# Chunked scan with states at tile borders, block-wise neighbourhood attention, and a gather that skips padding rows

### Which function is being tuned?

```
s_nb = einsum('brqhd,brkhd->bhrqk', qg, k_blk) * scale
s_nb = where(mask, s_nb + bias, NEG_INF)          # mask: 16 columns of 64
p = softmax(concatenate([s_nb, s_cx], axis=-1), axis=-1)
```

### What was edited?

1. **Neighbourhood.** A query tile is now 8 rows by 16 columns (`blocks`), so that only 2 or 3 of the 4 column blocks are keys. Two heads (e = 0, 1, in partitions 0 to 63 and 64 to 127) go in one iteration: 24 instead of 48. The bias is added in PSUM in place, ACT reads its exponent's input from PSUM, the second head's division is POOL's, the outputs' copy is ACT's, and POOL adds the masks to the bias per tile. Transposes go through one bank in chunks of 4. ModLinear writes Q and K in the new order and POOL a copy of H in it (`HB`) for V.
2. **StepSizes, Scan.** Sums run only inside a tile of 128 (11 matmuls instead of 34). Scan keeps a state at each tile border (4 for each direction), multiplies C by it (`off`), and makes decays only for the 4 diagonal 128 by 128 blocks of both directions.
3. **Experts.** `m.list` holds 1024 (`NONE`) for padding rows, and the gather has a bound.

```diff
 class Neighbourhood(Stage):
...
+        for i in range(n + 3):
+            if 2 <= i < n + 2:
+                turn(i - 2, 0)
+            if i >= 3:
+                out(i - 3, 0)
+            if 2 <= i < n + 2:
+                turn(i - 2, 1)
             if i + 1 < n:
                 scores(i + 1)
-            if i >= 2:
-                out(i - 2)
-            if 1 <= i <= n:
-                turn(i - 1)
+            if 2 <= i < n + 2:
+                turn(i - 2, 2)
+            if i >= 3:
+                out(i - 3, 1)
...
+    def blocks(q):
+        return (max(q - 1, 0), min(q + 2, LTT)) if q < LTT else (0, 0)
...
+            for e in range(2):
+                a = act.activation(self.p[:, i % 3, e, 0:self.tiles(q) * P], self.scores_of(i, e), ACT.Exp,
+                                   bias=st[:, e:e + 1], accum_out=st[:, 2 + e:3 + e])
...
 class Scan(Stage):
...
+                for t in range(LTT):
+                    a = act.activation(self.E[:, r, d, t * P:(t + 1) * P], k.ps[:, bank, t * P:(t + 1) * P], ACT.Relu,
+                                       bias=self.sums[:, t, d, r:r + 1], scale=-1.0)
+            a.then_inc(k.sig("sums_capped").sem, 1)
+            act.wait_ge(k.sig("sums_capped").sem, self.capped + r + 1)
+            act.activation(self.E[:, r], self.E[:, r], ACT.Exp, scale=-1.0).then_inc(k.sig("exp_ready").sem, 1)
...
+        pool.wait_ge(k.sig("x_tiles_taken").sem, self.xt_tak + 3)
+        for d in range(2):
+            a = pool.tensor_tensor(self.xdt[:, d].rearrange("p t (h c) -> p t h c", h=4),
...
+        decay(0)
+        state(1)
+        state(2)
+        decay(1)
+        state(3)
+        off(0)
+        off(1)
+        decay(2)
+        off(2)
+        off(3)
+        decay(3)
...
 class Experts(Stage):
...
             pool.indirect_dma_start(m.x_rows[:, p, :], None, self.h_rows,
-                                    bass.IndirectOffsetOnAxis(ap=m.col[:, p:p + 1], axis=0))\
+                                    bass.IndirectOffsetOnAxis(ap=m.col[:, p:p + 1], axis=0),
+                                    bounds_check=T - 1, oob_is_err=False)\
```

More of the change, by code:

```diff
@@ new lines, in blocks, with width, tiles, keys @@
+    def blocks(q):
+        return (max(q - 1, 0), min(q + 2, LTT)) if q < LTT else (0, 0)
+    @classmethod
+    def width(cls, q):
+        lo, hi = cls.blocks(q)
+        return (hi - lo) * P
+    @classmethod
+    def tiles(cls, q):
+        return cls.width(q) // P + 2
+    def keys(self, q, e):
+        window, context = list(range(*self.blocks(q))), [LTT, LTT + 1]
+        return window + context if e == 0 else context + window
+    def scores_of(self, i, e):
+        q = self.its[i][1]
+        w = self.width(q)
+        o = (i % 2) * 3 * 512
+        lo = (512 - w, 768)[e] if w else (512, 1024)[e]
+        return self.k.ps.rearrange("p a b -> p (a b)")[:, o + lo:o + lo + w + L]
@@ new lines, in gpsimd @@
+        load(0)
+        load(1)
+        pool.wait_ge(k.sig("stage_data").sem, self.data + 16)
+        for q in range(LTT):
+            mask(0, q)
+        for i, (hp, q) in enumerate(self.its):
+            pool.wait_ge(k.sig("recip_ready").sem, self.r_rdy + i + 1)
+            p = self.p[:, i % 3, 1, 0:self.tiles(q) * P]
+            pool.tensor_scalar(p, p, self.st[:, i % 8, 5:6], None, ALU.mult).then_inc(k.sig("second_probs_ready").sem, 1)
+            if q < LTT and hp < 3:
+                mask(hp + 1, q)
+            if q == LTT and hp + 2 < 4:
+                load(hp + 2)
@@ L1508, in scalar @@
         act.activation(self.e, self.e, ACT.Exp, scale=-1.0).then_inc(st.sem, 1)
+        act.wait_ge(st.sem, self.steps + 5)
+        act.activation(self.exps, self.raw, ACT.Exp).then_inc(k.sig("sum_exps").sem, 1)
     def vector(self, dve):
@@ L1602, in out @@
-        def out(r):
-            half = (r % 2) * 64
-            for t in range(NTT):
-                n = r * NTT + t
-                pe.wait_ge(k.sig("decayed_ready").sem, self.m_rdy + n + 1)
-                pe.matmul(k.ps[half:half + 64, 6 + r // 2, :], lhsT=self.xt[:, t, r * 64:(r + 1) * 64],
-                          rhs=self.M[:, t, :], start=t == 0, stop=t == NTT - 1)\
-                    .then_inc(k.sig("heads_ready").sem, 1)
-                if t == 3 and r < 3:
-                    spread(r + 1)
@@ new lines, in vector @@
+        decay(0)
[3 more added lines that the diff above has]
+        state(3)
+        off(0)
+        off(1)
+        decay(2)
+        off(2)
+        off(3)
+        decay(3)
+        for pair in range(2):
+            c = 2 * self.g + pair
+            dve.wait_ge(k.sig("heads_ready").sem, self.y_rdy + pair + 1)
+            dve.scalar_tensor_tensor(out=self.Y[:, c, :], in0=self.xs[pair][:, 0:T], scalar=k.vec("d_skip", c, c + 1),
+                                     in1=k.ps[:, (5, 0)[pair], :], op0=ALU.mult, op1=ALU.add)
@@ L2453, in constants @@
         put(name, m)
-    q = np.arange(P) % GRID_W
-    c0 = np.clip(q - 8, 0, GRID_W - 16)
-    kc = np.arange(GRID_W)
-    put("namask", np.where((kc[None] >= c0[:, None]) & (kc[None] < c0[:, None] + 16), 0.0, NEG))
+    q = np.arange(P)[:, None] % 16
+    masks = []
+    for block in range(LTT):
+        c0 = np.clip(16 * block + q - 8, 0, GRID_W - 16)
+        for near in range(*Neighbourhood.blocks(block)):
+            kc = 16 * near + np.arange(P)[None, :] % 16
+            masks.append(np.where((kc >= c0) & (kc < c0 + 16), 0.0, NEG))
+    put("namask", np.concatenate(masks, 1))
     put("iota", np.concatenate([np.broadcast_to(j, (P, P)), r + P * np.arange(LTT)[None, :]], 1))
```

636 lines of the change are left out of this document (377 added, 259 removed).

### Where does the old version spend its time?

One profiled execution on the slowest core, in us unless ns is written; L12 is line 12 of the kernel. 1 busy time (PEld: TensorE's weight loads), 2 busy tenths in 40 slices (PEclk: granted clock), 3 DMA queues, 4 the chain that ended last, 5 costly groups with the idle time before them and its releaser, 6 DMA issues. The chain is left out here.

```text
span 5336.6 us, 37571 instructions
## 1 busy us (share of the span) xinstructions
PE 4601.7 (86%) x13404; PEld 2303.2 (43%) x13404; DVE 1373.5 (26%) x2472; ACT 904.6 (17%) x1691; POOL 290.3 (5%) x373
## 2 busy tenths in 40 slices
PE   6989799999789988979988886888889789988984
PEld 3445355555443433434434354333334444444442
DVE  1055333310311123043211245444410221111114
ACT  1023111100101011021101053233210111111110
POOL 0010100000100000000000031000000011111113
PEclk8989899999899998989999897888899899999996
DMA  5211311123131011212221060000112168888885
GB/s 222 95 39 55 114 51 51 50 77 137 63 119 41 32 37 43 76 51 75 73 69 52 31 256 32 16 24 20 36 59 71 52 240 320 318 311 312 310 317 215
DMA packets 138945, 608.52 MB, mean 114 GB/s; under 512 B 14464, under 2 KB 16512, under 8 KB 111952
## 3 DMA queue, kind: packets, MB, share of 16 engines
q1 hardware_dynamic: 103056, 472.02, 25.4%
q0 software_dynamic: 25696, 98.25, 5.1%
q10 hardware_dynamic: 10080, 36.70, 1.7%
HBM read 532.47 MB, written 74.45 MB: 114 GB/s over the span
## 5 line engine op out<-in xcount | busy, mean ns | idle before, releaser
L683 PE MATMUL ps<-arena 128*128 128x512 f32 (+1 forms) x2624 | 929.2, 517 | 26.4 <-POOLq L2379 23.0
L494 PE MATMUL ps<-arena 128*128 128x512 f32 (+1 forms) x1760 | 696.1, 557 | 36.7 <-DVEq L2379 22.5
L683 PEld LDWEIGHTS ps<-arena 128*128 128x128 f32 x2624 | 500.7, 191 | 456.4 <-issue 425.4
L2083 PE MATMUL ps<-arena 128*128 128x512 f32 x1120 | 522.7, 620 | 91.3 <-DMA arena<-w_gate_up 89.2
L584 PE MATMUL ps<-arena 128*128 128x512 f32 (+1 forms) x1472 | 487.3, 491 | 35.1 <-ACTq L2379 23.6
L494 PEld LDWEIGHTS ps<-arena 128*128 128x128 f32 x1760 | 335.3, 191 | 397.9 <-issue 349.3
L584 PEld LDWEIGHTS ps<-arena 128*128 128x128 f32 x1472 | 278.5, 191 | 250.7 <-issue 192.5
L2083 PEld LDWEIGHTS ps<-arena 128*128 128x128 f32 x1120 | 215.2, 197 | 355.9 <-issue 328.0
L634 PE MATMUL ps<-arena 128*128 128x512 f32 x768 | 338.0, 603 | 11.7 <-DVEq L2379 10.0
L1243 PE MATMUL ps<-arena 128*128 128x512 f32 x640 | 277.3, 595 | 9.1 <-POOLq L2379 6.8
L2095 PE MATMUL ps<-arena 128*128 128x512 f32 x560 | 252.0, 592 | 1.0 <-DVE arena L2190 1.0
(11 more groups left out here) (274 smaller groups left out, 3899.3 us busy)
## 6 DMA issues: line engine op xcount, KB each, us to landing
arena<-w_gate_up SPq DMA_DIRECT2D x140, 1024.0 KB
arena<-ada SPq DMA_DIRECT2D x144, 512.0 KB, 5.8
arena<-w_down SPq DMA_DIRECT2D x70, 1024.0 KB, 8.9
arena<-ffn_in SPq DMA_DIRECT2D x88, 512.0 KB, 3.6
y_rows<-arena ACTq DMA_DIRECT2D x70, 512.0 KB, 9.4
y_rows<-arena POOLq DMA_DIRECT2D x8, 4096.0 KB, 47.4
arena<-ffn_out SPq DMA_DIRECT2D x32, 512.0 KB, 3.6
arena<-ret_qk SPq DMA_DIRECT2D x16, 512.0 KB, 4.9
```

The lines of the kernel that those rows point to most:

```text
L494: mm = pe.matmul(k.ps[:, 2 * s + t % 2, 0:w], lhsT=k.ring[:, u % SLOTS, (c % 8) * P:(c % 8 + 1) * P], rhs=self.rhs[:, c, o:o + w], start=c ...
L683: mm = pe.matmul(k.ps[:, 2 * s + j % 2, 0:w], lhsT=k.ring[:, u % SLOTS, c * P:(c + 1) * P], rhs=k.H[:, c, o:o + w], start=c == 0, stop=c = ...
L2083: mm = pe.matmul(k.ps[:, p, :], lhsT=m.xT[:, p, c, :], rhs=m.WG[:, p, c, :], start=c == 0, stop=c == KD - 1)
```

### How long did it take before?

| | us |
|---|---|
| median of 3 runs (lowest, highest) | 5358.55 (5353.62, 5374.47) |
| the profiled execution's own time | 5338.49 |
| its span | 5336.6 |
| Neighbourhood stage | 175.9 |
| four Scan stages | 67.4, 69.2, 69.7, 69.5 |
| StepSizes stage | 49.7 |
| Experts stage | 946.5 |

### What was expected?

Chains and hand-overs bound Neighbourhood, Scan and StepSizes; Experts lies between PE and the DMA engines. Gains 63+124+9+55 = 251 from 5338.5 give 5087.5, plus 20 to the median 5107, said as 5105; range 5040 to 5175.

### Faster or slower?

Change in run time: -4.5%.

The changed kernel takes 5116.21 us, median of 4 runs (5112.17 to 5122.07); the kernel before, on the same chip, 5356.09, median of 4 (5348.26 to 5374.47). The ratio is 0.9548, 95% interval 0.9522 to 0.9575. The forecast was 5105 with a range of 5040 to 5175.

What follows compares the result with a forecast made beforehand.

Steps and rivals of the forecast that it cites:

- Experts, 55 forecast: Experts: skipped padding rows shorten the waits for weights by 45 us, and 10 are added for clock: gain 55.
- 53x0.84 = 45: Experts: 53 of 70 blocks await weights, each wait shrinking by 0.84 us for 0.285 MB saved a block: 45 us.
- fewer packets of queue 0: Experts, a sign to look for: 4864 fewer packets in queue 0, with waits for weights of some 40 us.
- All waits for weights go: Rival 2, Experts: every wait for weights goes, a gain of 99 us instead of 55, kernel at 5061; chance 0.12.
- Scan, 38 forecast: Each Scan: a chain of spreads, exponentials, weighting and products takes 38 us; four take 152 instead of 275.8, gain 124.
- Neighbourhood, 113 forecast: Neighbourhood: PE's 88 us at 80% busy give 110, plus some 3 for the first mask: 113, a gain of 63.
- The drain of 0.17 at each change of kind: Neighbourhood: PE stands still 0.17 us between two kinds of matmul, 30 times a pair of heads, 20 us in all.
- Rivals 1 and 5: Experts: 1, padding rows cost as much as before, 5160, chance 0.17; 5, slow bounded gather on POOL, 5360 and more, 0.02.
- Rival 3, the low clock,: Clock stays low in attention and Scan: Neighbourhood 157, Scan 46 each, gain 175, kernel at 5183; chance 0.09.
- Rival 4, the port pair: Neighbourhood: POOL and DVE block each other at the divisions, 1.4 us in each of 24 iterations, 34 us: 5139; chance 0.10.
- StepSizes, 9 forecast: StepSizes: 22 instructions instead of 68 save 9.9 us, copies add 0.3 and 0.5: gain 9 (7 to 10).
- At nothing: Parts priced at zero: POOL's copies of H beside ModLinear, ACT's strided copies, the masks' DMA, two small DVE instructions in Router.

Runs made afterwards that it cites:

- the first experiment: The changed kernel with NONE at 0, so that Experts fetches the padding rows again (row 0): 5138.97 us, ratio 0.9608.
- early loads: The changed kernel with Experts' gate and up weights of the next block issued ahead of this block's down weights: 5000.32 us, ratio 0.9355.
- the twelve runs above: The twelve follow-up kernels, each the changed kernel with one or more edits: medians from 4991.03 to 5138.97 us.

### Why was the prediction near, and where it failed?

The nearness is in part luck. The forecast for the profiled execution was 5087.5, and it took 5112.2, 24.7 more: Experts gave 28 less than forecast and the unedited stages took 12, while the Scans gave 14 more and Neighbourhood 2.5. The forecast then added 20 us for the way from the profiled execution to the median, as seen once before the change; here that way was 4. So 5105 stands 11 from 5116.

- **Experts, 55 forecast, 26.6 in the profile and 23 by the medians of the first experiment: the mis-sized term.** The step was "53x0.84 = 45": each wait was to shrink by the time of the bytes that its block saves on average. The bytes fell as forecast, by 19.9 MB (the "fewer packets of queue 0" did not come: a row out of bounds keeps a small packet). The waits fell by 23.4, from 89.2 to 65.8, where "some 40 us" were to be left. The stage was held neither by PE nor by the mean rate of the DMA engines, between whose bounds the prediction placed it, but by 1 MB of down weights ahead of the gate and up weights that PE needs first. With that order mended the padding rows cost nothing (821.6 against 821.4). "All waits for weights go" was the rival with 5061; its waits did go, but by an edit that the change does not make. The added 10 us for clock did not come either: 0.97 in both profiles, and PE's busy time fell by 3.8.
- **Scan, 38 forecast, 32.3 to 35.4 measured.** The first spread was put at 3.0 and the second at 2.5 (from 20 to 22.5), scaled from four records in the same rows; in four row groups they take 1.14. In the second Scan the second spread ends 19.5 us after the barrier instead of 22.5, and what follows takes 15.9 against 15.5, so the whole error lies ahead: in the two spreads, and in the transposes and products before the first, which take 4.7 instead of the low clock's 5.6. That a Scan without the overlap takes 37.2 to 38.7, the forecast, is chance in part: a spread is 3.69 there, more than was forecast. VectorE's weighting beside GpSimd was near what the prediction had (5.07 for four, forecast from 1.371 against 0.751).
- **Neighbourhood, 113 forecast, 110.4 measured.** The number is right by two errors that cancel. The start, until the first masks are made, takes 12.1 us with PE busy for 4.7, and was put at 3; in the 98.3 us behind it PE is busy 89.9, 91% instead of the 80% taken from DiffAttention. The clock was lower than "near 0.95": 0.82 in the changed kernel, up to 0.88 in the others with this code, for 3 us between them. GpSimd was underrated, 67.5 instead of 51: its division of 640 takes 2.24, not 1.4. The row it was scaled from (1.650 for 768) is of an instruction with two multiplications, this one has a single one; why that is slower was not tried. The drain of 0.17 at each change of kind is real as work, but taking a third of them away did not shorten the stage, so the 20 us were no separate cost on its chain.
- **Rivals 1 and 5** did not come: the padding rows cost 23 to 45 us when they are fetched, and the bounded gather lands in 4.4 us instead of 4.9.
- **Rival 3, the low clock,** is true in small: the tail of a Scan ran at half clock, 7.2 us instead of 4.
- **Rival 4, the port pair:** VectorE and GpSimd do block each other, 0.740 us on average for VectorE's division of 512 that takes 0.49 alone, but rarely in the way that the rival priced: VectorE's division mostly starts first, 0.06 us ahead. Taking GpSimd's division away made the stage slower: PE's transposes then wait 7.0 us for VectorE's two divisions, 0.2 with early loads alone.
- **StepSizes, 9 forecast, 9.3 measured.** Nothing to add.
- **At nothing:** the ModLinear stage with GpSimd's copies takes 107.6 instead of 107.2, as forecast. The 12 us in unedited stages, DiffAttention 2.8 of them at a clock of 0.97 instead of 0.99, need no effect of the change: DiffAttention takes 153.7 at 0.99 in seven of the twelve runs above, and 156.5 or 156.6 at 0.97 in the other five.

### What carries over to other kernels?

Before pricing the bytes that an edit saves, look at the order in which one queue issues its loads beside the order in which the consumer needs them: a busy share of 0.86 and a wait named after a transfer look like bandwidth, and here they were 1 MB in the wrong place. The test is one profile with the loads swapped: if the share of the DMA engines rises and the waits go, it was not the amount of bytes. And work that is moved from VectorE to GpSimd or back is priced together with whatever stands beside it, since each stretches the other.

### What was not expected of the hardware?

- An index out of bounds in an indirect DMA still makes its packet, of 4 bytes: 10080 packets in the gather queue with 36.7, 16.8 and 0.04 MB alike. Dropping all of them, 8960 rows, was worth 16 us by the medians and 7 in the stage, 1 to 2 ns a row.
- The same DMA engines moved 298 GB/s in the changed kernel and 357 with early loads and more bytes.
- The value of a byte: 23 us for 19.9 MB of padding (45 in the stage), 75 for the 16.8 MB of real rows (62 in the stage), and nothing for the padding once the order was right (the real rows were not tried there). The padding was one row again and again; whether that makes it cheaper is open.
- VectorE's division of 512 took 2.06 us when GpSimd's instruction of 1.80 had started 0.03 before it, and 0.47 alone.
- Matmuls of 32 rows in four row groups overlap nearly fully (1.14 against 3.69 us for eight records); of alternating column halves a piece of eight showed nothing (0.66 against 0.67), and a piece of twelve 0.88 against 1.15.
